# Decay weights of block 1 in the last five row blocks of a chunk instead of all eight

**Profiler page.** One profiled execution on the slowest core, in us unless ns is written; L12 is line 12 of the kernel. 1 busy time (PEld: TensorE's weight loads), 2 busy tenths in 40 slices (PEclk: granted clock), 3 DMA queues, 4 the chain that ended last, 5 costly groups with the idle time before them and its releaser, 6 DMA issues.

```text
span 2143.8 us, 24385 instructions
## 1 busy us (share of the span) xinstructions
PE 2075.0 (97%) x9840; PEld 1721.7 (80%) x9840; DVE 1622.8 (76%) x1602; ACT 1190.2 (56%) x1035; POOL 76.9 (4%) x79
## 2 busy tenths in 40 slices
PE   8999999999999989999979999999999999999996
PEld 6788888788888777887867888888888888888885
DVE  5887554788545676547678988889888888988897
ACT  4445443444443533433526767677676767677674
POOL 2200000400000100001000000000000000000000
PEclk9999999999999989999989999999999999999998
DMA  6225454324554435544428989898998989899894
GB/s 244 99 99 179 177 186 176 131 96 170 184 184 177 171 113 208 192 177 167 169 103 313 373 338 373 327 386 326 382 371 340 373 328 383 317 397 370 339 369 175
DMA packets 75220, 535.06 MB, mean 250 GB/s; under 512 B 8528, under 2 KB 8688, under 8 KB 11104
## 3 DMA queue, kind: packets, MB, share of 16 engines
q1 hardware_dynamic: 72688, 525.43, 64.8%
q0 software_dynamic: 2416, 8.02, 1.1%
HBM read 532.37 MB, written 1.05 MB: 249 GB/s over the span
## 4 chain that ended last, share of the span: by engine, by line
PE 89%; DVE 8%; ACT 2%; issue 1%; DMA 0%; DVEq 0%; SPq 0%; ACTq 0%
PE bank L2484 14%; PE bank L2482 14%; PE bank L2483 14%; PE bank L1941 12%; PE bank L1943 12%; PE bank L1942 12%; DVE w_lo L1020 2%; PE bank L2053 2%; PE bank L2015 2%; PE bank L2039 1%; ACT w_hi L672 1%; PE bank L2208 1%; PE bank L2180 1%; PE bank L2407 1%; DVE x_lo L1058 0%
## 5 line engine op out<-in xcount | busy, mean ns | idle before, releaser
L1020 DVE TENSOR_TENSOR w_lo<-raw,w_hi 128x2048 fp32r<-128x2048 f32 x499 | 1124.4, 2292 | 212.4 <-ACT w_hi L672 212.0
L672 ACT ACTIVATE w_hi<-raw 128x2048 fp32r<-128x2048 f32 x499 | 927.3, 1911 | 137.8 <-PE bank L1943 89.2
L1941 PE MATMUL bank<-w_hi,x_hi 128*128 128x512 f32 x944 | 379.4, 402 | 18.5 <-DVE x_lo L1058 8.6
L1943 PE MATMUL bank<-w_lo,x_hi 128*128 128x512 f32 x944 | 371.5, 393 | 0.0
L1942 PE MATMUL bank<-w_hi,x_lo 128*128 128x512 f32 x944 | 370.9, 393 | 0.0
L2482 PE MATMUL bank<-w_hi,xe_hi 128*128 128x512 f32 x896 | 353.4, 394 | 0.0
L2484 PE MATMUL bank<-w_lo,xe_hi 128*128 128x512 f32 x896 | 349.4, 390 | 0.0
L2483 PE MATMUL bank<-w_hi,xe_lo 128*128 128x512 f32 x896 | 348.9, 389 | 0.0
L1941 PEld LDWEIGHTS bank<-w_hi,x_hi 128*128 128x128 f32 x944 | 179.3, 190 | 57.1 <-issue 17.7
L1943 PEld LDWEIGHTS bank<-w_lo,x_hi 128*128 128x128 f32 x944 | 179.1, 190 | 38.6
L1942 PEld LDWEIGHTS bank<-w_hi,x_lo 128*128 128x128 f32 x944 | 179.6, 190 | 34.2
(11 more groups left out here) (335 smaller groups left out, 1855.4 us busy)
## 6 DMA issues: line engine op xcount, KB each, us to landing
raw<-in_weights SPq DMA_DIRECT2D x499, 1024.0 KB, 4.8
x<-in_x SPq DMA_DIRECT2D x2, 512.0 KB, 5.3
gb<-in_ln_mix_g POOLq DMA_DIRECT2D x2, 512.0 KB, 3.8
gb<-in_ln_mix_b POOLq DMA_DIRECT2D x2, 512.0 KB, 4.9
gb<-in_ln_ffn_g POOLq DMA_DIRECT2D x2, 512.0 KB, 4.0
gb<-in_ln_ffn_b POOLq DMA_DIRECT2D x2, 512.0 KB, 5.1
out_x<-x SPq DMA_DIRECT2D x1, 1024.0 KB, 3.9
const<-in_const POOLq DMA_DIRECT2D x1, 644.0 KB, 5.8
```

What stands on the lines that cost most here:

```text
L672: act.activation(w_hi[splits.slot(body, step, k)][:, :], raw[slot][:, :], ACT.Copy).then_inc(*me.up(s.hi_made))
L1020: dve.tensor_tensor(w_lo[slot][:, :], raw[slot][:, :], w_hi[high][:, :].bitcast(F32), ALU.subtract)\
L1941: pe.matmul(out, hi[:, place, rows], w_hi[high][:, cols], start=first, stop=False)
L1943: mm = pe.matmul(out, hi[:, place, rows], w_lo[low][:, cols], start=False, stop=last)
```

**Old kernel.**

| | before |
|---|---|
| time, median of 3 runs | 2147.64 us (2146.55 to 2149.65) |
| the profiled execution: its time, its span | 2145.59 us, 2143.8 us |
| TensorE busy | 2075.0 us, 97% of the span |
| VectorE busy | 1622.8 us, 76% |
| ScalarE busy | 1190.2 us, 56% |
| chain that ended last | TensorE 89%, VectorE 8%, ScalarE 2% |
| ScalarE waits for the copied gates, layer 0, layer 1 | 6.6 us, 6.5 us |
| TensorE waits for the gates (`gm`), layer 0, layer 1 | 2.0 us, 1.9 us |
| granted TensorE clock, 65 to 69, 69 to 70, 70 to 76, 77 to 80 us | 1.00, 0.75, 0.50, 1.00 |

**Reference program.**

```python
proj = rms_norm(x, norm1_g) @ w_in
mq, mk, mv, mo, mi, mf, aq, ak, av = split(proj)      # mi, mf: input and forget gates
gf = log_sigmoid(mf + gate_f_b)
b = cumsum(gf)                                        # within a chunk
a = b + m_prev
dmat = where(lower, b[:, None] - b[None, :] + li[None, :], NEG_INF)
m_t = maximum(a, max(dmat, -1))
s = (q @ k.T) * exp(dmat - m_t[:, None])              # exp(...): the decay weights
h = (s @ v + ...) / maximum(abs(den), exp(-m_t))
```

**Patch.**

`decays` moves from ahead of row block 0 of chunk 4 to row block 2, behind the transposes placed there. `weights(n)`, one ahead of each row block before, is now issued ahead of row blocks 3 to 7: n = 0, then 1, then 2 and 3, 4 and 5, 6 and 7. ScalarE splits unit 11 of the weights before it waits for the gates and not between the decay weights 3 and 4; VectorE runs `channels(1)` before it copies the gates.

```diff
@@ ScalarE
-                high(11)
+                high(12)
                 act.wait_ge(*me.next(s.am_made))
                 act.activation(small[:, 96:112], small[:, 80:96], ACT.Exp, scale=-1.0).then_inc(*me.up(s.em_made))
-                for n in range(4):
-                    decay_weights(n)
-                high(12)
-                for n in range(4, 7):
+                for n in range(7):
                     decay_weights(n)
@@ VectorE
                 low(11)
+                channels(1)
                 dve.wait_ge(*me.next(s.am_full))
                 dve.tensor_copy(small[:, 64:96], bank[7][:, 0:32]).then_inc(*me.up(s.am_made))
-                channels(1)
@@ TensorE
-                if (c, kt) == (4, 0):
-                    pe.wait_ge(const_landed, 32)
-                    pe.wait_ge(s.masks_made.sem, 1)
-                    decays()
                 if (c, kt) == (4, 1):
                     chunk_read(3)
                     turn(rows_of(qk, 512), 2)
                 if (c, kt) == (4, 2):
                     pe.wait_ge(*me.at(s.rotated, 1))
                     turn(rows_of(art), 2)
+                    pe.wait_ge(const_landed, 32)
+                    pe.wait_ge(s.masks_made.sem, 1)
+                    decays()
                 if (c, kt) == (4, 4):
                     turn(rows_of(art, 512), 2)
                 if (c, kt) == (4, 6):
                     logits(0)
-                if c == 4:
-                    weights(kt)
+                if c == 4 and kt >= 3:
+                    for n in ((0,), (1,), (2, 3), (4, 5), (6, 7))[kt - 3]:
+                        weights(n)
```

**Outcome.** Run time went up by 1.1%.

| | before | after |
|---|---|---|
| median | 2148.64 us (4 runs, 2146.55 to 2150.44) | 2174.05 us (4 runs, 2168.68 to 2176.09) |
| ratio to before, 95% interval | | 1.0113 (1.0094 to 1.0133) |
| the profiled execution: its time, its span | 2145.59 us, 2143.8 us | 2172.16 us, 2170.2 us |
| mean granted TensorE clock of that execution | 0.985 | 0.975 |

The kernel became slower by 1.1%, about 25 us, five times the loss that was forecast. In the page, the clock row now has a 7 in its second slice of 40 (54 to 109 us) and an 8 in the ninth, where the kernel before had 9 in both; that is where block 1's two fifth chunks lie.

The account below looks back on a forecast made before the run. TensorE was taken to bound the kernel (97% busy). Per layer, 1.9 us for the order of work plus 0.7 us for the clock gave 2.6 us, 5.2 us for both: 2152.8 us, range 2149.6 to 2156.8.

Parts of the forecast that it names:

- TensorE's early work filled a gap which another engine sets: Before row block 0 of chunk 4: TensorE waits until VectorE's eviction at 73.7 us; the change keeps this wait, unfilled.
- The sum for the order of the work: Behind the eviction: 1.9 us of transposes plus one decay weight of 1.2 us, less savings, leaves 1.9 us per layer.
- what was to come back: Per layer: 0.66 us of decay weight 1's wait for copied gates, about 0.5 us for three or four fewer switches.
- the clock would rise again behind the gap: After TensorE's waits: rise at the same time costs 0.3 us, some 3 us later 1.6 us; 0.7 us average per layer.
- both layers should behave alike: Block 1's two layers: the change acts once in each, 2.6 us per layer, 5.2 us for both.
- the exponentials fit behind a row block: Exponentials for the decay weights: 0.73 us a pair, fitting behind a row block of 1.36 us.
- little would be lost later: Next chunks: little of the 2.6 us per layer should be lost later, since other engines wait for TensorE there.

**Why the prediction was wrong.**

The main cause of the slowdown is TensorE's granted clock. Behind the gates' transposes of the changed kernel it was 0.50, the 1.2 GHz level, for 31 us in layer 0, and in layer 1 it fell for three spells of 3 us behind the pairs of decay weights, though TensorE had no idle time in those stretches. Summed up, the missing clock is 20.3 of the 24.1 us that the two layers lost, each taken from the landmark at the start of its fifth chunk (GpSimd zeroes `kz`) to that at its end (GpSimd loads the next parameters).

What brings the clock down is shown in part. The change puts the small products of the fifth chunk closer together: 24 transposes in a row in row block 2 (16 of them of 4x4), and in the last three row blocks two decay weights in a row, twelve small products each time, four of each six with four rows of stationary operand. Adding 18 full matmuls per layer between the weights of the pairs, 8.2 us of work that nothing needs, left no spell at the pairs and made the changed kernel 9.4 us faster (2164.6 instead of 2174.1 us). Adding six per layer ahead of the small transposes of the gates, 2.8 us in all, made it 8.5 us faster. In both cases all four runs had a higher mean clock (0.984 to 0.985, and 0.979 to 0.981) than the changed kernel's four (0.973 to 0.978). But the spell of 31 us began 14 us ahead of the first pair, and in three traces one layer has the same 24 transposes with no spell behind them; what starts and ends the long spell stays open.

Point by point:

- That TensorE's early work filled a gap which another engine sets, and that the change leaves the gap and takes the filling out, was right. After the change TensorE waited 4.16 us for the low parts of row block 0 and then 1.12 us for VectorE's eviction, and went on at 74.3 us, where it had been at 73.9 us before with the transposes and a decay weight already done.
- The sum for the order of the work was 3.1 us more to do behind the gap, 1.2 us back, 1.9 us per layer left. The runs bear out this size. What the clock doesn't explain is 15.9 - 14.2 = 1.7 us in layer 0 and 8.2 - 6.1 = 2.1 us in layer 1, 3.8 us for both, the very sum of the forecast. That it fits so closely is partly luck: 0.66 us of what was to come back is idle time of the weight loads, while the matmuls themselves had idled 0.26 us there, and after the change layer 0 has a new wait of 0.38 us for VectorE in row block 2 that the forecast didn't have.
- That the clock would rise again behind the gap at the same time or some 3 us later, 0.7 us per layer on average, is the step that failed. It asked only how long the spell that the gap starts would last. That spell ended early in layer 0, where the clock was back at 1.00 by 74 us, and about 1.2 us later than before in layer 1, by the landmarks. What was missed is that a new spell could begin without any idleness, in work that the change packs together. In place of 0.7 us the clock took 14.2 us and 6.1 us. The forecast counted a decay weight as 1.2 us wherever it stood; in the long spell it cost 2.1 us, and each matmul of 512 columns next to it 0.43 us instead of 0.23 us.
- That both layers should behave alike was wrong for the same reason: one lost 15.9 us, the other 8.2 us.
- That the exponentials fit behind a row block even when two weights follow each other was right: after the change TensorE has no wait for ScalarE's exponentials.
- That little would be lost later was right in its sense, that the waits at the layer's end would not swallow the delay: both layers pass their loss on in full, and 24.1 of 26.6 us arose in the two layers behind the first landmark.

Two rivals don't account for the loss. That the longer idleness makes the loss: with the 4 us gap put into the kernel before, nothing else changed, it took 2154.0 us instead of 2149.3 us, with a single spell behind the gap, of 7 us in layer 0 and 10 us in layer 1, and the full clock for 60 us and more after it. That the order alone does: with the gates' transposes back at their old place and only the pairs kept, the order has almost nothing left to cost, and still each layer had a spell of 10 us that began right at the second pair; the median was 2157.2 us beside 2149.3 us, the ratio 1.0027. One thing weakens this: of 31 runs of the kernel before, 22 took 2145.3 to 2150.9 us with mean clocks of 0.984 to 0.986, and nine took 2152.9 to 2155.7 us with 0.980 to 0.982, as low as with the pairs alone (0.981 or 0.982 in nine of ten runs). So the clock can also cost the kernel before some us more in a part of its runs; the one traced execution took 2145.6 us, and no trace shows where the others lose it.

The parts don't add up simply. Pairs alone cost 6 to 8 us, pairs and late transposes with the gaps filled 11 to 14 us, everything together 25 us. Each of three additions, full products in the idle gaps, ahead of the gates' transposes or inside the pairs, took away 8 to 10 us, and none of their traces has a spell of over 7 us in layer 0, so the long spell may have needed several of these together. Nor does every pair bring a spell: with the gaps filled, layer 0's three pairs ran at the full clock, and with the longer gap and the early transposes layer 1's did. How the chip decides was not settled, nor why layer 0 had one long spell where layer 1 had three short ones; there is one trace of each kernel. The other three executions of the changed kernel had mean clocks of 0.973 to 0.978 beside 0.975 in the profiled one, so its share of low clock is typical.

The Trainium skill, page "TensorE: Matmul & The Clock Gate", section "HAM oscillation — how this bites in real kernels", tells of waits during which TensorE idles, after which its clock is halved. The 4 us gap put in alone agrees: 0.52 of the clock from 72 to 79 us. The 31 us at 0.50 with a busy time of 31.00 us go beyond that: idleness by the profile doesn't explain them, and here the measurement decides. The same page's section "Wait — 56ns, not 53.3ns?" gives 426.7 ns from start to start for 512 columns at the lower clock and 215.7 ns at the higher; the traces agree with the first (0.43 us in the spell), and have 0.23 us for the second.

**What to carry to other kernels.**

Where TensorE is the bottleneck, look at the granted clock in short windows over the stretch that a change packs more tightly, and not only at its idle time: small products that were harmless one by one between full ones went together here with half the clock for all the work around them. Keep small work spread among the full products, and leave early what sits in the shadow of another engine's wait. If a stretch is suspected, add a few full matmuls into a bank that is overwritten anyway: if the kernel gets faster and its mean clock higher, the clock was the price.

**What was not expected of the hardware.**

- A busy TensorE at half clock: 31.00 of 31.00 us busy with a granted clock of 0.50, after 24 transposes in a row, and with single decay weights, then pairs of them, between the row blocks.
- Work added to the bottleneck engine that shortened the kernel: with 8.2 us added it took 9.4 us less, and with 2.8 us added 8.5 us less.
- The kernel before, run beside the experiments, varied from 2145.3 to 2155.7 us, 0.5%; and its slower runs had the lower mean clocks. A single run of the kernel with only the longer gap (2151.7 to 2155.1 us) would not have been told apart from it.
